# A hybrid attention and recurrence layer on eight cores: the first weight block and the norm's weight move from the sync engine's DMA queue to ScalarE's

### What is the reference?

```python
def rms_norm(x, g):
    xf = x.astype(jnp.float32)
    y = xf * lax.rsqrt(jnp.mean(xf * xf, axis=-1, keepdims=True) + EPS)
    return (y * g.astype(jnp.float32)).astype(x.dtype)

def hybrid_mixer(h, w_in, ...):
    proj = jnp.einsum('btd,de->bte', h, w_in)
    aq, ak, av, ag, iq, ik, iw, hq, hf, hi, hg = split_columns(proj)
    o_attn = sparse_attention(aq, ak, av, iq, ik, iw, idx_k_g, idx_k_b)
    o_attn = rms_norm(o_attn, attn_norm_g) * jax.nn.silu(ag)
    o_hgrn = rms_norm(hgrn2(hq, hf, hi, lower_bound), hgrn_norm_g).reshape(B, T, HGRN_WIDTH)
    o_hgrn = o_hgrn * jax.nn.silu(hg)
    mixed = jnp.concatenate([o_attn, o_hgrn], axis=-1)
    return jnp.einsum('bte,ed->btd', mixed, w_out)
...
    for l in range(DEPTH):
        h = h + hybrid_mixer(rms_norm(h, mix_norm[l]), w_in[l], ...)
    y = rms_norm(h, final_norm)
```

### What does the change do?

The first `av` weight chunk and the norm's weight (`gain_x`, 4 KB) are issued by ScalarE ahead of its first step, in that order. The sync engine skips both and issues `xT 0, xT 1, w av 1, w av 2, ...`.

```diff
@@ -38,6 +38,7 @@
 WARMING = 11
+BY_ACT = [("w", "av", 0), ("gain",)]
 LEVELS = 6
@@ -538,6 +539,8 @@
             for step in ON_SP:
                 kind = step[0]
+                if step in BY_ACT:
+                    continue
                 if kind == "xT":
                     load(xT[:, step[1], :], tokens_t[step[1]], s_xT[step[1]])
@@ -551,8 +554,6 @@
                     load(xk[:, k % XBUFS, :, :], tokens_k[k], s_xk[k % XBUFS])
-                elif kind == "gain":
-                    load(gain_x, mix_g, s_gain)
                 elif kind == "tables":
@@ -653,6 +654,13 @@
                 act.wait_ge(s_a, steps[0])
 
+            for step in BY_ACT:
+                if step[0] == "w":
+                    c = step[1:]
+                    assert RAW_FORMER[c] is None
+                    act.dma_start(raw(c), w_first[c[1]]).then_inc(s_loaded[RAW_SLOT[c]], 16)
+                else:
+                    act.dma_start(gain_x, mix_g).then_inc(s_gain, 16)
             for step in ON_ACT:
                 kind = step[0]
```

### What does the profiler show before the change?

The page is one execution under the profiler, slowest core; times in us unless marked ns, Lnnn a source line. Parts: engine busy times, 40 slices in busy tenths (PEclk is TensorE's granted clock), DMA queues, the critical chain, the costliest instruction groups (busy, mean ns, idle before and its releaser), DMA issues.

```text
span 184.9 us, 2960 instructions; the slowest of 8 cores (181.0 to 184.9 us)
## 1 busy us (share of the span) xinstructions
PE 171.7 (93%) x1055; PEld 143.4 (78%) x1055; DVE 137.9 (75%) x245; ACT 102.2 (55%) x165; POOL 39.4 (21%) x37
## 2 busy tenths in 40 slices
PE   6599999999999999995999999999899999999950
PEld 5377787779999989995989989977667776888730
DVE  0389952489668799969999999799899975156661
ACT  4479912577225599455486625216569525957161
POOL 4000074445000000007600505050910000251031
PEclk9979999999999999999799999999799999999997
DMA  4899995299926369329302306599942543330002
GB/s 105 239 299 329 323 307 177 64 248 292 325 86 203 137 190 254 127 97 248 113 7 106 117 2 200 175 242 305 346 162 97 183 114 113 117 115 0 2 0 57
DMA packets 10414, 30.62 MB, mean 166 GB/s; under 512 B 1440, under 2 KB 1568, under 8 KB 10400
## 3 DMA queue, kind: packets, MB, share of 16 engines
q1 hardware_dynamic: 10192, 30.04, 53.5%
q10 hardware_dynamic: 208, 0.40, 0.8%
HBM read 29.90 MB, written 0.26 MB: 163 GB/s over the span
## 4 chain that ended last, share of the span: by engine, by line
PE 79%; DMA 8%; ACT 4%; DVE 3%; issue 2%; POOL 1%; SPq 0%; POOLq 0%; ACTq 0%; DVEq 0%
PE psum L1203 15%; PE psum L1206 14%; PE psum L1209 14%; PE psum L1377 9%; PE psum L1267 7%; PE psum L1281 6%; DMA w_raw<-w_chunks 5%; DMA w_raw<-w_first 3%; PE psum L1389 2%; PE psum L1340 2%; PE psum L1258 2%; PE psum L1364 2%; DVE work L1043 2%; PE psum L1199 1%; PE psum L1415 1%
## 5 line engine op out<-in xcount | busy, mean ns | idle before, releaser
L683 ACT ACTIVATE w_hi<-w_raw 128x1024 fp32r<-128x1024 f32 (+2 forms) x43 | 42.6, 1004 | 22.1 <-PE psum L1281 8.0
L514 DVE TENSOR_TENSOR w_lo<-w_raw,w_hi 128x1024 fp32r<-128x1024 f32 (+2 forms) x36 | 40.7, 1147 | 5.8 <-ACT w_hi L683 5.8
L1203 PE MATMUL psum<-hT_hi,w_hi 128*128 128x264 f32 (+1 forms) x136 | 41.0, 302 | 2.0 <-DVE f L931 2.0
L1209 PE MATMUL psum<-hT_hi,w_lo 128*128 128x264 f32 (+1 forms) x136 | 40.2, 296 | 0.0
L1206 PE MATMUL psum<-hT_lo,w_hi 128*128 128x264 f32 (+1 forms) x136 | 40.2, 295 | 0.0
L514 POOL TENSOR_TENSOR w_lo<-w_raw,w_hi 128x1024 fp32r<-128x1024 f32 x7 | 16.8, 2407 | 59.7 <-ACT w_hi L683 59.7
L1203 PEld LDWEIGHTS psum<-hT_hi,w_hi 128*128 128x128 f32 (+1 forms) x136 | 26.0, 191 | 3.6 <-DVE f L931 2.2
L1206 PEld LDWEIGHTS psum<-hT_lo,w_hi 128*128 128x128 f32 (+1 forms) x136 | 26.0, 191 | 1.1
L1209 PEld LDWEIGHTS psum<-hT_hi,w_lo 128*128 128x128 f32 (+1 forms) x136 | 25.9, 191 | 0.7
L1377 PE MATMUL psum<-aT,xk 128*128 128x256 f32 (+2 forms) x80 | 22.4, 421 | 0.9 <-ACT G L779 0.9
L1377 PEld LDWEIGHTS psum<-aT,xk 128*128 128x128 f32 (+2 forms) x80 | 15.0, 203 | 6.5 <-issue 3.6
(11 more groups left out here) (195 smaller groups left out, 284.8 us busy)
## 6 DMA issues: line engine op xcount, KB each, us to landing
w_raw<-w_chunks SPq DMA_DIRECT2D x42, 512.0 KB, 6.8
xk<-tokens_k SPq DMA_DIRECT2D x8, 320.0 KB, 8.1
xT<-tokens_t SPq DMA_DIRECT2D x8, 264.0 KB, 9.0
w_raw<-w_first SPq DMA_DIRECT2D x4, 256.0 KB, 6.6
w_raw<-w_ik SPq DMA_DIRECT2D x1, 288.0 KB, 11.4
consts<-t_consts SPq DMA_DIRECT2D x1, 278.5 KB, 11.6
kcos<-t_kcos SPq DMA_DIRECT2D x1, 264.0 KB, 13.7
ksin<-t_ksin SPq DMA_DIRECT2D x1, 264.0 KB, 15.2
```

The lines of the kernel that those rows point to most:

```text
L514: return eng.tensor_tensor(low_part(c), raw(c), high_part(c).bitcast(F32), ALU.subtract)
L683: act.activation(high_part(c), raw(c), ACT.Copy).then_inc(whi.sem, 1)
L1203: pe.matmul(dst, a_hi, m_hi, start=first, stop=False)
L1209: return pe.matmul(dst, a_lo, m_hi, start=False, stop=last)
```

### How long did it take before?

| | |
|---|---|
| time, median of 2 runs | 195.82 us (186.3 and 205.33) |
| time of the profiled execution | 186.98 us |
| its span, core 7 | 184.9 us |
| spans of the eight cores | 181.0 to 184.9 us |
| TensorE matmul busy | 171.7 us (93%) |
| VectorE busy | 137.9 us (75%) |
| ScalarE busy | 102.2 us (55%) |
| chain that ended last | PE 79%, DMA 8% |
| of it, DMA `w_raw<-w_first` | 3% |

### What was expected?

The first 8 us were taken as bound by the first weight block. A start 1.1 to 1.2 us earlier, a few tenths possibly lost at the second block and a possibly shorter slow clock gave about -1.2 us: 186.3 to 185.1, range 183.0 to 187.6 us.

### Faster or slower?

The kernel now needs 1.0% more time.

The change makes the kernel slower by 1.0%: the ratio of the times after to the times before is 1.010, with a 95% interval of 1.006 to 1.014, over 15 runs of the kernel before and 17 of the changed one. Left out of every ratio are the runs in which some cores ran at a granted clock near 0.83 whatever they executed, and the few that took over 1.5% more than the fastest of their kernel: here 2 before and 11 after, which is why the plain median after is 203.92 us; the others took 185.15 to 187.50 us before and 187.58 to 189.44 us after. The profiled execution took 188.86 us against 186.98 us. The spans of its eight cores average 184.55 us against 182.65 us before, 1.90 us more.

The account below looks back on a forecast made before the run.

Parts of the forecast that it names:

- The weights' earlier issue: Start-up: the first weight block is issued about 0.9 us sooner, at about 0.75 us, no longer behind the norm's weight.
- The tokens at 4.6 us: Start-up: the first token block, sharing the DMA engines with the weight block, slows from 3.84 to about 4.6 us.
- the forecast 1.1 to 1.2 us: Start of real matmuls on TensorE: near 6.5 instead of 7.6 us, a gain of 1.1 to 1.2 us.
- The norm's weight ... should land near 5: Start-up: the norm's weight, behind the weights on ScalarE's queue, lands near 5 us; scaling the first tokens lasts until about 5.7.
- The clock: TensorE near 8 to 12 us: the 0.50 clock follows the idle gap and may shrink with a 0.5 us gap; unsized.
- An earlier start should reach the end almost whole: TensorE, idle from 6.0 to 7.6 us, is nearly always busy afterwards, so an earlier start carries almost whole to the end.
- The other side as it was named: Shared bandwidth: tokens and norm's weight land near 7 us, first scaling waits last, start about 8.6 us, time 187.3 us.

### Why was the prediction wrong?

The prediction was 185.1 us, 1.2 us faster than 186.3; the kernel became slower by 1.0%, about 1.9 us. The main cause: the norm's weight, moved behind the weight block on ScalarE's queue, lands last of all that the first product needs, at 7.09 us as a mean of the cores where it landed at 3.81 before. The scaling of the tokens waits for it on all eight cores, and the weights' split stands behind the scaling. With that wait alone taken away, and every load as in the changed kernel, the time was 0.9966 of the kernel before instead of 1.010.

- **The weights' earlier issue: right.** They were to be issued at 0.75 us and to leave the small load behind them. They are, and land at 5.12 us as a mean, where their split before could start only at 6.43.
- **The tokens at 4.6 us: right in kind, too small in size.** The delay was put at 0.8 us from the 3.84 us of core 7; as a mean of the cores it was 1.3 us (3.65 to 4.96), on core 7 2.5 us (6.30). With the wait for the norm's weight gone, the first matmul came at 7.05 against 7.20 us before, 0.15 us sooner and not the forecast 1.1 to 1.2 us.
- **"The norm's weight ... should land near 5": the step that failed.** It was priced as a small load directly behind 256 KB. That price is true of one queue: with all loads on the sync engine in the order tokens, weights, norm's weight, it landed at 4.96 us. With two queues it was 7.09 (7.4 on core 7), and the cause is the traffic of the other queue: the sync engine, freed of two loads, had by then issued a second token block and further weight blocks, and with it held back until the norm's weight had landed, that load landed at 4.79. Nor is it a matter of small loads: with the two loads of ScalarE's queue exchanged, the norm's weight landed at 3.84, the weights at 7.58, and the kernel was slower by 0.7%. The Trainium skill says in "DMA: Bandwidth & Descriptors", section "Issuing engines are not separate DMA queues", that loads issued from different engines run on the same 16 DMA engines and interleave, and that issuing from several saves only the time of issue. The trace agrees: the issue of the weights came 0.9 us sooner, and the tokens landed 1.3 us later.
- **The clock: right place, wrong sign.** A shorter gap was to shorten the stretch at a granted clock of 0.50. The gap became longer, 1.8 to 3.1 us where it had been 0.7 to 1.7, and the half-rate stretch came on all eight cores instead of two. These are the PE rows of core 0, of the kernel before and then of the changed one:

```profile
8.04 0.39 PE L1209 MATMUL psum<-w_hi,hT_lo 128*128 128x512 f32 x1
8.26 0.40 PE L1203 MATMUL psum<-w_hi,hT_hi 128*80 128x512 f32 x1
8.50 0.40 PE L1206 MATMUL psum<-w_lo,hT_hi 128*80 128x512 f32 x1
8.74 0.39 PE L1209 MATMUL psum<-w_hi,hT_lo 128*80 128x512 f32 x1
```

```profile
9.81 0.63 PE L1211 MATMUL psum<-w_hi,hT_hi 128*80 128x512 f32 x1
10.24 0.63 PE L1214 MATMUL psum<-w_lo,hT_hi 128*80 128x512 f32 x1
10.66 0.63 PE L1217 MATMUL psum<-w_hi,hT_lo 128*80 128x512 f32 x1
11.09 0.63 PE L1211 MATMUL psum<-w_hi,hT_hi 128*128 128x512 f32 x1
```

  The starts lie 0.22 to 0.24 us apart before and 0.43 after, for 512 columns: 2.4 and 1.2 GHz. Over the eight cores 62 matmuls run at half rate after and 14 before, (62 - 14) x 0.20 us / 8 = 1.2 us a core. How much of that counts is not shown. Between the first matmul and the norm's sum (the start of TensorE's sums of squares near 25 us, which the end follows) the loss grows by 1.79 - 1.31 = 0.48 us, and the clock is the likely reason. For it speaks the kernel with the two loads of ScalarE's queue exchanged, in which six cores at half rate took 17.0 to 17.3 us from the one mark to the other and the two at full rate 16.2 us; against it, the two half-rate cores of the kernel before took 17.3 us and the six others 16.5 to 18.0. With the wait for the norm's weight gone, no core fell to half rate. The Trainium skill, "TensorE: Matmul & The Clock Gate", in its part 1, puts it that "the default state is throttled, and activity releases the throttle"; the trace agrees in that the half rate follows idle time, and the full rate comes back while matmuls run (from 14.0 us on core 7 after).
- **"An earlier start should reach the end almost whole": this did not hold either.** With the weights put ahead of the norm's weight on the one queue, the first matmul came 0.80 us sooner and the norm's sum only 0.27 us sooner; the time, 0.9971 with an interval of 0.9918 to 1.0024, cannot be told from no change, nor from the whole 0.8 us. With only the norm's weight moved to ScalarE's queue, the first matmul came 1.15 us sooner and the norm's sum 0.88 us later. The second blocks take the gain back: with the weights ahead on the one queue TensorE stood 0.89 us for them at 10.16 us on core 0, with only the norm's weight moved 1.51 us at 10.14 us. A later start was carried for the most part or whole: 1.31 us became 1.79 with the change, 1.18 us became 0.86 with the two loads of ScalarE's queue exchanged.
- **The other side as it was named** had the norm's weight landing near 7 us, the scaling as the last wait and the start at 8.6 us, for 187.3 us. That is what happened, with the start at 8.51 us as a mean. The loss came out higher than the 1.0 us named, and the clock, which was not in it, is the likely difference. The tokens were not near 7 us with it, but at 4.96.

Left open is what sets the size of the delay on the DMA engines. Most cores show a lull of up to a microsecond within 3.6 to 6 us (in slices of 0.3 us, one or more below 100 GB/s on all eight cores before and on five after), and the landing times of single cores differ by over 2 us (the tokens of the changed kernel: 4.03 to 6.30 us). Which packets it hits may decide between an early and a late landing; that was not tried.

### What carries over to other kernels?

Before a load is moved to a second queue, list what the first instruction needs, and look at which of these loads stands second there: the queue that was relieved runs ahead and takes the DMA engines from it, and a load of 4 KB can come 3 us later than before. In the two kernels that put two loads on ScalarE's queue, the second one landed last of all, at 7.09 and 7.58 us; with both loads left on the sync engine's queue, either order did about equally well (0.9971, with an interval that holds 1). And a gain at the start of a program is worth only what the second blocks allow: on the five cores that started first, at 5.5 to 6.0 us, of the two kernels that moved one of the two loads alone, TensorE stood for the second blocks, fell to half rate and reached the norm's sum last (25.89 to 27.84 us, the other cores by 25.30). A loss at the start counts for the most part or whole (1.18 us became 0.86, 1.31 became 1.79). Judge such a change by a mark behind the start-up, not by the first matmul.

### What did the runs show of the hardware?

- **A queue is relieved, and the kernel's 4 KB load comes 2.1 us later** than behind the same 256 KB on a single queue (7.09 against 4.96 us), and 2.3 us later than with the other queue held back (4.79).
- **A lull of the DMA engines in the first microseconds.** The throughput of core 0 in slices of 0.3 us, 0 to 12 us, in the kernel with the norm's weight first on ScalarE's queue:

```profile
GB/s 0 0 0 0 0 0 28 162 327 337 229 126 140 209 70 7 14 0 77 145 338 378 247 287 328 198 253 391 362 308 204 211 246 273 265 248 282 329 390 348
```

  Between 4.5 and 5.4 us next to nothing moves, though the weight block, issued at 1.20 us, is still under way (it lands at 8.2). Other cores and kernels show such a lull too, many of them a weaker one (in the changed kernel the lowest slice of a core between 3.6 and 6 us is 38 to 130 GB/s); it was not explained.
- **The row of the granted clock can miss a stretch.** On cores 2 and 5 of the changed kernel it reads 1.00 from 8 to 14 us, but from 10.21 to 14.04 us (core 2) the matmuls of 512 columns start 0.42 to 0.43 us apart, as they do for a while on the cores whose row reads 0.72 for the same window. The distance of the starts is the safer reading.
